# A gated linear attention stage whose head outputs are built and normalised transposed

## What was changed

The output products swap their operands: state and values become the weights, so that an output tile has 128 value columns on the partitions and 64 tokens free, and each product becomes two (e = 0, 1). The loops over the directions are merged, so that each direction's update and outputs stand together. The squares are made by VectorE and summed over the partitions by two matmuls against a matrix of ones, which give the sum on every partition. Scale, root and reciprocal then act on 256 columns instead of 2, gain and scale are applied in one operation per half, and the transposes are gone. The sums stand after step 1 and the scaling after step 4 of the next head; the root of ScalarE comes after the logarithm. Left out of the diff are the lists of semaphore names.

```diff
@@ -1388,10 +1388,9 @@
         kd = sb("lkd", [P, 2, NT, P])
         att = sb("latt", [P, 2, 2, P])
         S = sb("lS", [P, 2, DV])
-        otok = sb("lotok", [P, 2, DV])
-        sq = sb("lsq", [P, 2, DV])
-        osum = sb("losum", [P, 2])
-        oinv = sb("loinv", [P, 2])
+        oT = sb("loT", [P, 2, LAT])
+        sq = sb("lsq", [P, 2, LAT])
+        orow = sb("lorow", [P, LAT])
         loaded = [ctx.enter_context(nc.semaphore(f"gla_w{p}")) for p in range(2)]
         mod_ring = sb("mod_ring", [P, 3, KT // 2, 512])
         mod_sum = sb("mod_sum", [P, 8, 512])
...
@@ -1521,12 +1520,11 @@
                                             e1[:, d, 2 * t:2 * t + 2, :].rearrange("p c i -> p (c i)"), start=True, stop=True)
                         ins.then_inc(gram_mm, 1)
 
-                def turned(h):
-                    pe.wait_ge(n_v, h + 1)
-                    for t in range(2):
-                        for e in range(2):
-                            ins = pe.transpose(ps[4][:, e * LAT + t * P:e * LAT + (t + 1) * P], otok[:, t, e * P:(e + 1) * P], ident)
-                    ins.then_inc(turn_mm, 1)
+                def squares(h):
+                    for e in range(2):
+                        pe.wait_ge(sq_v, 2 * h + e + 1)
+                        ins = pe.matmul(ps[4][:, 0:LAT], ones, sq[:, e, :], start=(e == 0), stop=(e == 1))
+                    ins.then_inc(sum_mm, 1)
 
                 for part in range(8):
                     project(0, part)
@@ -1546,30 +1544,29 @@
                                     pe.wait_ge(ss[d], 7 * h + i - 1)
                                 pe.matmul(ps[d + 2 * (i % 2)][:, 0:DV], kd[lo:lo + C, d, t, :], v[lo:lo + C, h % 2, t, :],
                                           start=True, stop=True).then_inc(ups[d], 1)
-                        if i >= 4:
-                            places = []
-                            for d in range(2):
-                                t, half = steps[d][i]
-                                lo = half * C
-                                places.append((t, half, lo, ps[4 + d][lo:lo + C, (t - 2) * DV:(t - 1) * DV]))
-                            for d, (t, half, lo, o) in enumerate(places):
+                            if i >= 4:
                                 pe.wait_ge(ss[d], 7 * h + i)
                                 if i == 4:
                                     pe.wait_ge(e_v, 8 * h + 4 * d + 4)
                                     if h:
-                                        pe.wait_ge(y_v, h)
-                                pe.matmul(o, e3[:, h % 2, d, (t - 2) * 2 + half, :], S[:, d, :], start=True, stop=False)
-                            for d, (t, half, lo, o) in enumerate(places):
-                                pe.matmul(o, att[lo:lo + C, d, t - 2, lo:lo + C], v[lo:lo + C, h % 2, t, :],
-                                          start=False, stop=True).then_inc(o_mm, 1)
+                                        pe.wait_ge(o_v, 2 * h)
+                                        pe.wait_ge(var_v, h)
+                                for e in range(2):
+                                    oc = (t - 2) * P + lo
+                                    o = ps[4 + d][:, e * LAT + oc:e * LAT + oc + C]
+                                    pe.matmul(o, S[:, d, e * P:(e + 1) * P],
+                                              e3[:, h % 2, d, (t - 2) * 2 + half, :], start=True, stop=False)
+                                    ins = pe.matmul(o, v[lo:lo + C, h % 2, t, e * P:(e + 1) * P],
+                                                    att[lo:lo + C, d, t - 2, lo:lo + C], start=False, stop=True)
+                                ins.then_inc(o_mm, 1)
                         if h + 1 < GLA_H:
                             project(h + 1, i)
-                        if h and i == 2:
-                            turned(h - 1)
+                        if h and i == 1:
+                            squares(h - 1)
                     if h + 1 < GLA_H:
                         inside(h + 1)
                         project(h + 1, 8)
-                turned(GLA_H - 1)
+                squares(GLA_H - 1)
                 pe.wait_ge(mod_v, 8 * KT)
                 for m in range(4 * 8):
                     ins = pe.matmul(ps[2][:, m:m + 1], mod_sum[:, m // 4, m % 4 * P:(m % 4 + 1) * P], ones[:, 0:1],
@@ -1700,26 +1697,29 @@
                 def norm(h, part):
                     if part == 0:
                         dve.wait_ge(o_mm, 8 * h + 8)
-                        o2 = lambda b: ps[b][:, :].rearrange("p (t n) -> p t n", t=2)
-                        dve.tensor_copy(otok[:, :, :], o2(4)).then_inc(o_v, 1)
+                        if h:
+                            dve.wait_ge(y_v, h)
+                        o2 = lambda b: ps[b][:, :].rearrange("p (e t) -> p e t", e=2)
+                        dve.tensor_copy(oT[:, :, :], o2(4)).then_inc(o_v, 1)
                         dve.wait_ge(o_v, 2 * h + 1)
-                        dve.tensor_tensor(otok[:, :, :], otok[:, :, :], o2(5), ALU.add).then_inc(o_v, 1)
+                        dve.tensor_tensor(oT[:, :, :], oT[:, :, :], o2(5), ALU.add).then_inc(o_v, 1)
+                        dve.wait_ge(o_v, 2 * h + 2)
+                        for e in range(2):
+                            dve.tensor_tensor(sq[:, e, :], oT[:, e, :], oT[:, e, :], ALU.mult).then_inc(sq_v, 1)
                     elif part == 1:
-                        dve.wait_ge(sq_a, h + 1)
-                        dve.tensor_scalar(oinv[:, :], osum[:, :], 1.0 / DV, EPS, ALU.mult, ALU.add).then_inc(var_v, 1)
-                    elif part == 2:
+                        dve.wait_ge(sum_mm, h + 1)
+                        dve.tensor_scalar(orow[:, :], ps[4][:, 0:LAT], 1.0 / DV, EPS, ALU.mult, ALU.add).then_inc(var_v, 1)
+                    else:
                         dve.wait_ge(std_a, h + 1)
-                        dve.reciprocal(oinv[:, :], oinv[:, :]).then_inc(inv_v, 1)
+                        dve.reciprocal(orow[:, :], orow[:, :]).then_inc(inv_v, 1)
                         dve.wait_ge(inv_v, h + 1)
-                        dve.tensor_tensor(otok[:, :, :], otok[:, :, :], oinv[:, :].unsqueeze(2).broadcast_to([P, 2, DV]),
-                                          ALU.mult).then_inc(n_v, 1)
-                    else:
-                        dve.wait_ge(turn_mm, h + 1)
+                        dve.wait_ge(sq_v, 2 * h + 2)
+                        for e in range(2):
+                            dve.scalar_tensor_tensor(oT[:, e, :], oT[:, e, :], vec[:, V_GLAN + e:V_GLAN + e + 1], orow[:, :],
+                                                     ALU.mult, ALU.mult).then_inc(n_v, 1)
+                        dve.wait_ge(n_v, 2 * h + 2)
                         dve.wait_ge(silu_a, 2 * h + 2)
-                        for e in range(2):
-                            ins = dve.scalar_tensor_tensor(ybT[:, 2 * h + e, :], ps[4][:, e * LAT:(e + 1) * LAT],
-                                                           vec[:, V_GLAN + e:V_GLAN + e + 1], rb[:, h % 2, e, :], ALU.mult, ALU.mult)
-                        ins.then_inc(y_v, 1)
+                        dve.tensor_tensor(ybT[:, 2 * h:2 * h + 2, :], oT[:, :, :], rb[:, h % 2, :, :], ALU.mult).then_inc(y_v, 1)
 
                 for part in range(8):
                     decay(0, part)
@@ -1729,11 +1729,13 @@
                             state(h, i)
                         if h and i == 0:
                             norm(h - 1, 0)
-                        if h and 1 <= i < 4:
-                            norm(h - 1, i)
+                        if h and i == 2:
+                            norm(h - 1, 1)
                         if h + 1 < GLA_H:
                             decay(h + 1, i)
-                for part in range(4):
+                        if h and i == 4:
+                            norm(h - 1, 2)
+                for part in range(3):
                     norm(GLA_H - 1, part)
                 dve.wait_ge(mod_mm, 1)
                 dve.tensor_tensor(modT[:, 2 * KT:6 * KT, 0], ps[2][:, 0:4 * KT], vec[:, V_BMOD + 2 * KT:V_BMOD + 6 * KT], ALU.add)
@@ -1741,20 +1743,16 @@
             @block.scalar
             def _(act):
                 def root(h):
-                    act.wait_ge(o_v, 2 * h + 2)
-                    for t in range(2):
-                        ins = act.activation(sq[:, t, :], otok[:, t, :], ACT.Square, accum_out=osum[:, t:t + 1])
-                    ins.then_inc(sq_a, 1)
                     act.wait_ge(var_v, h + 1)
-                    act.activation(oinv[:, :], oinv[:, :], ACT.Sqrt).then_inc(std_a, 1)
+                    act.activation(orow[:, :], orow[:, :], ACT.Sqrt).then_inc(std_a, 1)
 
                 for h in range(GLA_H):
-                    if h >= 2:
-                        root(h - 2)
                     act.wait_ge(lns_v, h + 1)
                     act.activation(lns[:, :, :], lns[:, :, :], ACT.Exp).then_inc(exp_a, 1)
```

(10 more changed lines are left out.)

## What the kernel has to compute

```python
def gla_chunked(q, k, v, log_a, s0):
    ...
    gcum = jnp.cumsum(log_a..., axis=-2)            # within a chunk of 64
    ref = gcum[..., c // 2:c // 2 + 1, :]
    attn = jnp.einsum('bhnik,bhnjk->bhnij', q * jnp.exp(gcum - ref), k * jnp.exp(ref - gcum))
    attn = jnp.where(incl, attn, 0.0)
    intra = jnp.einsum('bhnij,bhnjv->bhniv', attn, v)
    qg = q * jnp.exp(gcum)
    kd = k * jnp.exp(gcum[..., -1:, :] - gcum)
    gl = jnp.exp(gcum[..., -1, :])

    def step(s, xs_n):
        o_n = intra_n + jnp.einsum('bhck,bhkv->bhcv', qg_n, s)
        s = s * gl_n[..., :, None] + jnp.einsum('bhck,bhcv->bhkv', kd_n, v_n)
        return s, o_n
```

## Where the time went without the edit

| what | value |
|---|---|
| time, median of 3 | 2749.08 us (2748.9 to 2759.81) |
| the profiled execution's own time | 2749.08 us |
| its span in the trace | 2747.3 us, mean granted TensorE clock 0.947 |
| busy over the span | TensorE 2458.9 us (90%), weight loads 1698.2, VectorE 1244.6 (45%), ScalarE 873.0 (32%) |
| 570 to 620 us | TensorE 49.63 of 50 us busy, VectorE 41.51, clock 1.00 |
| 620 to 670 us | TensorE 49.63 of 50 us busy, VectorE 40.89, clock 0.97 |
| last head, 712 to 716 us | TensorE 2.04 of 4 us busy, clock 0.50 |
| last head, 716 to 724 us | TensorE 6.99 of 8 us busy, clock 0.65 |
| last head, 724 to 728 us | TensorE 2.65 of 4 us busy, clock 1.00 |
| modulation products, 732.2 to 746 us | TensorE 13.80 of 13.8 us busy, clock 0.50 |
| one VectorE reciprocal of 128x256 elsewhere in the program | 1.75 us |

### Its profile

How to read it: one execution, slowest core, us unless ns; L and a number is a source line. 1 busy time by engine, 2 the same in 40 slices (tenths; PEclk the granted TensorE clock), 3 DMA queues, 4 the chain that set the end, 5 groups by cost and what they waited for, 6 DMA issues and landing times. The chain is left out here.

```text
span 2747.3 us, 43114 instructions
## 1 busy us (share of the span) xinstructions
PE 2458.9 (90%) x17416; PEld 1698.2 (62%) x17417; DVE 1244.6 (45%) x2882; ACT 873.0 (32%) x1889; POOL 158.3 (6%) x177
## 2 busy tenths in 40 slices
PE   6789999599799999999899988987897999888998
PEld 4667777376598443333333333326777999867998
DVE  4457776388466111111111111115756565676664
ACT  4255454223253111111111111114335355335453
POOL 0333433000000000000000000000000000000000
PEclk8889998899799999999999999998888999988999
DMA  6521210543068999999999999995313556313553
GB/s 217 72 63 40 55 33 2 163 144 126 28 197 277 397 409 409 409 409 409 409 408 409 409 409 408 409 378 176 92 36 111 163 175 178 100 54 108 173 184 114
DMA packets 254674, 601.83 MB, mean 219 GB/s; under 512 B 26146, under 2 KB 82697, under 8 KB 253449
## 3 DMA queue, kind: packets, MB, share of 16 engines
q1 hardware_dynamic: 253388, 598.58, 60.9%
q10 hardware_dynamic: 1085, 0.45, 0.1%
HBM read 594.57 MB, written 4.39 MB: 218 GB/s over the span
## 5 line engine op out<-in xcount | busy, mean ns | idle before, releaser
L2499 PE MATMUL banks<-moe_raw,moe_xs 128*64 128x512 f32 x2048 | 474.6, 601 | 30.7 <-DMA moe_raw<-in_w_gu 29.4
L2964 PE MATMUL banks<-xs_r,w_hi 128*128 128x272 f32 (+1 forms) x1408 | 408.2, 290 | 23.1 <-DVE w_raw_r L3432 14.4
L2968 PE MATMUL banks<-xs_r,w_raw_r 128*128 128x272 f32 (+1 forms) x1408 | 406.6, 289 | 0.0
L2965 PE MATMUL banks<-xs_r,w_hi 128*128 128x272 f32 (+1 forms) x1408 | 405.1, 288 | 0.0
L2499 PEld LDWEIGHTS banks<-moe_raw,moe_xs 128*64 128x64 f32 x2048 | 134.4, 137 | 301.4 <-issue 222.3
L2448 DVE TENSOR_TENSOR gu<-banks,vec 128x512 f32<-128x512 f32 x64 | 44.3, 692 | 601.8 <-PE banks L2529 601.7
L3248 ACT ACTIVATE w_hi<-w_raw 128x512 fp32r<-128x512 f32 (+1 forms) x416 | 251.6, 617 | 201.6 <-PE banks L2968 163.5
L3432 DVE TENSOR_TENSOR w_raw_r<-w_raw,w_hi 128x512 fp32r<-128x512 f32 (+1 forms) x416 | 268.1, 677 | 68.4 <-ACT w_hi L3248 64.0
L2964 PEld LDWEIGHTS banks<-xs_r,w_hi 128*128 128x128 f32 x1408 | 268.3, 191 | 27.2 <-issue 24.8
L2499 PE MATMUL banks<-moe_raw,moe_act 128*64 128x512 f32 x1024 | 240.4, 599 | 40.2 <-DMA moe_raw<-in_w_down 38.6
L2968 PEld LDWEIGHTS banks<-xs_r,w_raw_r 128*128 128x128 f32 x1408 | 268.4, 191 | 2.2
(11 more groups left out here) (508 smaller groups left out, 4096.9 us busy)
## 6 DMA issues: line engine op xcount, KB each, us to landing
moe_raw<-in_w_gu SPq DMA_DIRECT2D x256, 1024.0 KB, 18.5
moe_raw<-in_w_down SPq DMA_DIRECT2D x128, 1024.0 KB, 18.6
w_raw<-in_w_ff SPq DMA_DIRECT2D x256, 256.0 KB, 3.0
w_raw<-in_w_in SPq DMA_DIRECT2D x112, 256.0 KB, 2.7
gdn_w<-in_w_in SPq DMA_DIRECT2D x32, 512.0 KB, 4.0
mod_ring<-in_w_mod SPq DMA_DIRECT2D x16, 1024.0 KB, 5.2
ring_mod<-in_w_mod SPq DMA_DIRECT2D x8, 1024.0 KB, 18.5
wh<-in_w_in SPq DMA_DIRECT2D x8, 1024.0 KB, 9.7
```

Of the source, the lines that this page charges most:

```text
L2499: ins = pe.matmul(out if ph == "d" else out.rearrange("p (j x) -> p j x", x=P), x[:, 2 * q + k, :], w[:, c * 512:(c + 1) * 512] if ph == " ...
L2964: pe.matmul(bank, w_hi, x[:, 0, 0:n_cols], start=first, stop=False)
L2965: pe.matmul(bank, w_hi, x[:, 1, 0:n_cols], start=False, stop=False)
L2968: ins = pe.matmul(bank, w_lo, x[:, 0, 0:n_cols], start=False, stop=last)
```

## Measured

Slower: a run takes 1.5% more time than it did.

The changed kernel takes 2794.46 us (median of 4 runs, 2786.96 to 2801.11), the kernel before on the same chip 2754.36 us (2748.9 to 2759.81). The ratio is 1.0147 with a 95% interval of 1.0117 to 1.0178: slower by about 40 us. The profiled spans are 2788.3 and 2747.3 us. Executions of one kernel differ here by some 20 us, so that parts of the 40 us are read from the stage's own rows and not from whole times.

What follows compares the result with a forecast made beforehand. TensorE was taken to bound the stage until the last head. Three heads at 7 us gave 21, gate waits 1.5, the last head 1, its end minus 2: +21.5 us, so 2770 us, range 2758 to 2781.

Steps and rivals of the forecast that it cites:

- TensorE bounds the heads that carry projections: Until the last head, TensorE has no idle time and VectorE has slack at 41 of 50 us, so added TensorE work adds time.
- A step costs 1.4 us more: Output products of each step: 16 records at 0.148 to 0.175 us, 2.4 to 2.8 us instead of 1.16, about +1.4.
- the lost pairing of updates: Directions run one after the other: state updates of three steps in four at 0.95 us instead of 0.63, about +1 a head.
- Two sums for four transposes: In each of three heads, two 256-column sums replace four transposes on TensorE: 0.9 us against 0.5, +0.4 a head.
- a longer wait for the gate evacuation: VectorE squares 0.84 us ahead of the gate evacuation for which TensorE already waits: +1.5 us over two heads.
- The last head adds 1 us: Last head, without projections: the 4 us wait for normalised tokens goes, output steps grow, at half clock more so: about +1.
- its end gives 2 back: After the last head, TensorE's 3.84 us wait before its transposes shortens; modulation products start about 2 us earlier.
- The strongest way to the other side: Last head idles less, clock stays high, short products overlap, steps cost nothing more: about 2741 us; over 0.5% faster given 0.04.

## Afterwards

### Why the forecast of a loss was right and its size too small

The main cause is the output products on TensorE: their new operands, and the order in which products on 128 and on 64 rows alternate. With only the products changed, and the old normalisation kept, the kernel took 1.0153 times the time of before (1.0118 to 1.0187), as the whole change does with 1.0147 (1.0117 to 1.0178). With only the new normalisation it took 1.0012 (0.999 to 1.0033). With the same new products in another order one run took 2768.03 us, so that the order alone is worth most of the loss. The forecast was 2770 us, at most 2781; measured were 2794.46 us beside 2754.36 for the kernel before.

Of a forecast addition of 21.5 us and a measured one of 38.4 in this stage, the difference is 16.9 us. The step that failed most is the last head, put at -1 us in all and measured at +10.0: 11 us, since its output steps ran at half clock throughout. The output steps of the three heads ahead of it, put at 6.6 us a head and measured at 7.6, are 3 us. Projection groups in part at half clock, which the forecast did not have, are 3.3 us. The sums of the first of these heads, forecast but not there, take 0.4 off again.

**TensorE bounds the heads that carry projections: right.** In these heads its groups follow one another both before and after, but for one wait in each of two heads (below), and of 38.4 us that the stage gained, 28.4 arose there.

**A step costs 1.4 us more, and the lost pairing of updates 0.3: too small, together it is 2.0.** The forecast had two prices from another stage, 0.148 us a record in a run of four and 0.175 where the row form changes (the number of rows of the array that a product uses), which make 2.4 to 2.8 us for 16 records, and it took 2.6. Here each pair of records is followed by a pair of another form (128 rows, then 64 rows), and every record takes 0.18 us: 2.92 us instead of 1.16, an addition of 1.76. The updates went from 0.63 to 0.89 us, +0.26. Together a step went from 1.79 to 3.81 us. The last output step of a head has no update and adds 1.54 (6.36 us for 4.82 with the projection group ahead of it), so a head adds 3 x 2.02 + 1.54 = 7.6 us where the forecast had 6.6. The first such head, which has no normalisation in it, shows just that, +7.6.

What the alternation costs was measured by reordering the same products: both updates first, then two of 128 rows, two of 64 rows, and so again. The step fell from 3.81 to 2.54 us, and the kernel to 2768.03 us. Four records of 128 rows then took 0.59 us and four of 64 rows 0.37, since the two directions' 64-row products lie on different rows and, by these starts, overlap. That is 1.01 us a step from order alone on the products (about 0.3 on the records of 128 rows, 0.7 on those of 64), and 0.26 on the updates. What is left over the 1.79 us of before, 0.75 us a step, goes with the swap itself, 16 records of 64 columns for eight of 256; this part was not taken apart. The Trainium skill says under "TensorEngine Tiling (Array Packing)", Key Properties, that a change of the tiling mode drains TensorE, while different tiles can work at the same time. The traces fit both halves: a record of 128 rows takes 0.18 us in pairs against 0.147 in fours, and one of 64 rows 0.09 where the two directions stand side by side. The drain itself is not a row of the profile.

**Two sums for four transposes, and a longer wait for the gate evacuation: right, but for one head.** The forecast gave 0.4 us for the sums to each of three heads, and the first of them has none. The sums take 0.95 us (631.35 to 632.30) for 0.53 of the transposes, and the wait before the query projection is 1.16 and 1.17 us in the two heads where it was 0.37; the forecast had 1.5 us for both together, and measured are 1.6. The reciprocal and the longer scaling fall into VectorE's slack in these heads. Steps, sums and wait are 7.6 + 0.4 + 0.8 = 8.8 us of the 10.5 and 10.4 that the two later heads with projections added. The remaining 1.7 and 1.6 are one projection group more a head in part at half clock (5.41 us at 663.00, 5.27 at 684.33 and 5.41 at 721.08, for one of 5.37 before): each costs 1.6 to 1.7 us.

**The last head adds 1 us, and its end gives 2 back: wrong, it adds 10.** This is the larger part of the error. The forecast let the 4 us wait for the previous head's normalisation go, let the output steps grow by about 5 (+1 with the wait), and gave 2 us back at the end. In the rows the stretch ahead of the output steps became 2.9 us shorter (10.35 to 7.50), and the wait in it did not go but fell from 4.00 to 2.18. The output steps took 23.3 us for 9.6, which is +13.7. The end gave back 0.9: its wait fell from 3.84 to 1.97 as forecast, but the sums, at half clock, took 1.87 us where the transposes took 0.91.

What the forecast had wrong about the steps is the clock: it priced them at half clock only in part. Before, the clock came back after the first output step; after the change it did not. The granted clock was 0.50 from 742.5 to 768.7 us, with TensorE busy in all 26.2 us. Two records that take 0.365 us in the heads before take 0.62 here. Three steps at 6.43 us (745.50 to 751.93) instead of 3.81, and the last 4.93 instead of 2.92, are 9.9 us. By this estimate the last head at full clock would have come out about as before. The order of the products enters here too: in the reordered kernel the last head took 25.68 us, 1.0 more than before, though its clock was 0.50 for its last 12.8 us of output steps.

The clock goes with the products. With the new products and the old normalisation it was 0.50 for 23.2 busy us; with the old products and the new normalisation, after the same 2.19 us wait at the start of the head, 0.97 for the first three output steps and 0.50 only for the last, behind two more waits; in the kernel before it was 0.50 for the first output step and 0.98 for the others, from 721.4 to 727.7 us. Moving the sums back by two steps, so that TensorE did not wait for the squares, left it at 0.50 (there a wait of 1.80 us for a state took the place, so a last head without any wait was not tried). In the reordered kernel it fell to 0.50 within the output steps, at 734.1 us, 5.6 us after its last wait. In the heads with projections the clock fell without any wait as well: before the group at 663.00 us TensorE had been busy for 35 us at full clock. In one trace of each kernel, projection groups behind an output step ran in part at half clock with the changed kernel (two), with the new products alone (three) and with the sums moved back (two), and never in the kernel before, with the new normalisation alone, or with the reordered products. So a stretch of 64-column products under 128 weight columns, without wide projections between them, does not hold or win back the full clock here; which property of them decides stays open.

**The strongest way to the other side, about 2741 us, rested on short products that overlap and on a clock that stays up: neither came.** The overlap is there to be had for the 64-row products once they stand side by side, but the run with them so, 2768.03 us, still lay above the kernel before (2747.52 to 2766.21 us in 13 runs).

### What to carry to other kernels

Before swapping weights and moving operand, count the records and their form: eight of 256 columns, paired on halves of the array, cost 1.16 us, 16 of 64 columns 2.92, and 1.91 when the forms stood in groups. Price short products from rows with the same neighbours, not from a run of equal ones. Where an engine chain without wide products stands at the end of a stage, price it at half clock as well, because a busy TensorE did not keep its clock there. Where short products of two forms are independent, put those of one form side by side, and those on different halves of the array next to each other: that was worth about 26 us here.

### What was not expected of the hardware

TensorE was busy without a gap for 26 us and was granted 1.2 GHz (0.50) when all that it did were 64-column float32 products and state updates of 64 rows. Between the 16-record projections of 256 columns the same products ran at full clock in most steps, though a projection group that followed them fell in part to half clock twice (5.41 us instead of 3.72, at 663.00 and 721.08 us), the first time after 35 us in which TensorE was busy without a gap at 2.4 GHz.

The order of independent products with one and the same arithmetic was worth 1.27 us of a 3.81 us step.
